# Key pages scored beside the search, and the selection applied as a factor

## What was changed

The pages pieces are split. "Keys" pieces (17) begin beside the index scores and run on beside the search; they take the exponential of the scores of every key, selected or not, and keep it in 16 buffers of their own (`Pall`, bf16). "Values" pieces (17 places for 16 slabs and a tail) follow the search; VectorE multiplies the kept exponentials by a factor of 1 or 0 (`SEL`) and sums them, and TensorE multiplies by the values. The index pieces stand 1.0 groups apart in place of 1.34 up to the end of the scores. All gathers go through four page buffers in one order, and GpSimd's gathers and weight loads are issued in the order of the groups. Index keys and cached keys share two transpose banks. The small tiles of this part lie over the rotation tables now, and the fill of `ones_f` on GpSimd comes after the query stage.

```diff
-    PIECES = [("weights", 0)] + [("scores", j) for j in range(17)] + [("new", 0)]
-    PIECES += [("bracket", j) for j in range(4)] + [("search", k) for k in range(KS)]
-    PIECES += [("pages", n) for n in range(18)] + [("last", j) for j in range(2)]
-            t_piece += 2.68 if PIECES[n_pc][0] == "pages" else 1.34
+    at_index = spread_over(INDEX_PIECES, [3.7 + 1.0 * n_ for n_ in range(18)] + [21.7 + 1.34 * n_ for n_ in range(19)])
+    at_keys = spread_over(KEY_PIECES, [12.2, 16.5, 20.5, 24.2] + [26.5 + 2.2 * n_ for n_ in range(13)])
+    at_values = spread_over(VALUE_PIECES, [54.5 + 2.0 * n_ for n_ in range(19)])
+    pieces_at = [at_index.get(g_, []) + at_keys.get(g_, []) + at_values.get(g_, []) for g_ in range(len(groups))]
...
+            def gather_page(n):
+                src = ck2 if n < 16 else cv2
+                if n < 4:
+                    g.wait_ge(s_ttr, TBN["ki", 4 * n + 3] + 1)
+                elif n < 20:
+                    g.wait_ge(s_ttr, TBN["k", n - 4, 1] + 1)
+                else:
+                    g.wait_ge(s_spv, n - 19)
+                g.indirect_dma_start(out=PG[n % 4], out_offset=None, in_=src,
+                                     in_offset=bass.IndirectOffsetOnAxis(ap=idx16[:, n % 16:n % 16 + 1], axis=0)).then_inc(d_pg[n % 4], 16)
...
-                            ins = v.tensor_scalar(out=NBs[:, :, t], in0=I_all[:, :, t], scalar1=sm5[:, 52 + t:53 + t], scalar2=NEG,
-                                                  op0=ALU.is_lt, op1=ALU.mult)
+                            ins = v.tensor_scalar(out=SEL[:, :, t], in0=I_all[:, :, t], scalar1=sm5[:, 52 + t:53 + t], scalar2=1.0,
+                                                  op0=ALU.is_ge, op1=ALU.mult)
...
-                        v.tensor_tensor(out=Sm.rearrange("p j g (h t) -> p j (g h) t", h=4),
-                                        in0=ps[2][:, 0:256].rearrange("p (j gh t) -> p j gh t", j=8, t=4),
-                                        in1=NBs[:, c * 8:(c + 1) * 8, :].unsqueeze(2).to_broadcast([128, 8, 8, 4]),
-                                        op=ALU.add).then_inc(s_sm, 1)
+                        v.scalar_tensor_tensor(out=Pb[j % 2].rearrange("p j t e -> p (j t) e"),
+                                               in0=Pall[j].rearrange("p j t e -> p (j t) e"), scalar=3.0e38,
+                                               in1=SEL[:, j * 8:(j + 1) * 8, :].rearrange("p j t -> p (j t)").unsqueeze(2).to_broadcast([128, 32, 8]),
+                                               op0=ALU.min, op1=ALU.mult).then_inc(s_pb, 1)
+                        zsum(j, Pb[j % 2].rearrange("p j t e -> p e t j"))
...
-                        ac.activation(out=Pb[c % 2], in_=Sm, func=AF.Exp, scale=SCALE).then_inc(s_pb, 1)
+                    if c >= 0:
+                        ac.wait_ge(s_ss, c + 1)
+                        ac.activation(out=Pall[c].rearrange("p j t e -> p j e t"), in_=ps[4][:, 0:256].rearrange("p (j e t) -> p j e t", j=8, e=8), func=AF.Exp,
+                                      scale=SCALE).then_inc(s_pe, 1)
```

More of the change, by code:

```diff
@@ L98, in build_program @@
     ONES = sb([128, 128], BF16)
+    o_rope = cur[0]
     CONST = sb([128, NCONST_COLS], F32)
@@ L206, in build_program @@
     R7 = Region(o_r3)
-    kiTg = [R7.sb([128, 8, 128], BF16) for _ in range(2)]
-    KTc = [alloc_at(o_r3 + 2048 * j, [128, 4, 2, 128], BF16) for j in range(2)]
-    o_tm = R7.o
+    kiTg = [R7.sb([128, 4, 128], BF16) for _ in range(2)]
+    KTc = [R7.sb([128, 4, 2, 128], BF16) for _ in range(2)]
     tmpi = R7.sb([128, 8, 64], F32)
[L211 to L215, removed]
-    assert R7.o <= o_r3 + 8192
+    assert R7.o <= o_r3 + 8192
+    R8 = Region(o_rope)
+    Pb = [R8.sb([128, 8, 4, 8], BF16) for _ in range(2)]
+    junk_s = R8.sb([128, 4, 132], BF16)
+    ones_f = R8.sb([128, 128], F32)
+    Dw = R8.sb([128, 64], F32)
+    assert R8.o <= o_rope + 17 * 48 * 4
+    Pall = [alloc_at(o_B + 8192 + 512 * c, [128, 8, 4, 8], BF16) for c in range(16)]
     I_all = alloc_at(o_B + 16384, [128, 129, 4], F32)
-    NBs = I_all
+    SEL = I_all
     sm5 = alloc_at(o_B + 16384 + 2112, [128, 64], F32)
@@ L223, in build_program @@
     Pn = R6.sb([128, 2, 16], BF16)
-    Sn = R6.sb([128, 2, 16], F32)
+    Pm = R6.sb([128, 2, 16], BF16)
     Zp = R6.sb([128, 2, 32], F32)
@@ L393, in build_program @@
     KS = 14
-    PIECES = [("weights", 0)] + [("scores", j) for j in range(17)] + [("new", 0)]
-    PIECES += [("bracket", j) for j in range(4)] + [("search", k) for k in range(KS)]
-    PIECES += [("pages", n) for n in range(18)] + [("last", j) for j in range(2)]
[L398 to L403, removed]
-            t_piece += 2.68 if PIECES[n_pc][0] == "pages" else 1.34
-            n_pc += 1
@@ L406, in build_program, with spread_over @@
-    assert n_pc == len(PIECES)
-    pages_group = [next(gi_ for gi_, pc_ in piece_of.items() if pc_ == ("pages", n)) for n in range(18)]
+    INDEX_PIECES = [("weights", 0)] + [("scores", j) for j in range(17)] + [("new", 0)]
+    INDEX_PIECES += [("bracket", j) for j in range(4)] + [("search", k) for k in range(KS)]
+    KEY_PIECES = [("keys", j) for j in range(17)]
+    VALUE_PIECES = [("values", j) for j in range(17)] + [("last", j) for j in range(2)]
+    def spread_over(pieces, times):
+        out, t_group, n_pc = {}, 0.0, 0
+        for gi_, (u_, side_, n_) in enumerate(groups):
+            t_group += CHW[units[u_][2]][1] / 384.0
+            if n_pc < len(pieces) and t_group >= times[n_pc]:
+                out[gi_] = [pieces[n_pc]]
+                n_pc += 1
+        assert n_pc == len(pieces)
+        return out
@@ new lines, in build_program @@
+    at_index = spread_over(INDEX_PIECES, [3.7 + 1.0 * n_ for n_ in range(18)] + [21.7 + 1.34 * n_ for n_ in range(19)])
+    at_keys = spread_over(KEY_PIECES, [12.2, 16.5, 20.5, 24.2] + [26.5 + 2.2 * n_ for n_ in range(13)])
+    at_values = spread_over(VALUE_PIECES, [54.5 + 2.0 * n_ for n_ in range(19)])
+    pieces_at = [at_index.get(g_, []) + at_keys.get(g_, []) + at_values.get(g_, []) for g_ in range(len(groups))]
+    TBN = {}
+    for pcs_ in pieces_at:
+        for what_, j_ in pcs_:
+            if what_ == "scores" and j_ < 16:
+                TBN["ki", j_] = len(TBN)
+            elif what_ == "keys" and j_ < 16:
+                TBN["k", j_, 0] = len(TBN)
+                TBN["k", j_, 1] = len(TBN)
@@ L409, in build_program, with group_of @@
+    def group_of(pc):
+        return next(g_ for g_, pcs in enumerate(pieces_at) if pc in pcs)
+    pool_loads = [(load_groups[l - NF], 0, l) for l in range(NF, 20)]
+    for n_ in range(32):
+        if n_ < 4:
+            g_ = group_of(("scores", 4 * n_ + 3))
+        elif n_ < 20:
+            g_ = group_of(("keys", n_ - 4))
+        else:
+            g_ = group_of(("values", n_ - 19))
+        pool_loads.append((g_, 1, n_))
+    pool_loads.sort()
     TB = (1, 5)
@@ L439, in build_program @@
                                     "ep", "mul", "mix")]
-        s_sp, s_ix, s_sd1, s_wb, s_str, s_skt, s_sdb, s_sch, s_sia, s_bp, s_bm, s_bc = [
-            sem("s_" + n) for n in ("sp", "ix", "sd1", "wb", "str", "skt", "sdb", "sch", "sia", "bp", "bm", "bc")]
+        s_sp, s_ix, s_sd1, s_wb, s_ttr, s_tev, s_sdb, s_sch, s_sia, s_bp, s_bm, s_bc = [
+            sem("s_" + n) for n in ("sp", "ix", "sd1", "wb", "ttr", "tev", "sdb", "sch", "sia", "bp", "bm", "bc")]
         d_ki = [sem("d_ki%d" % j) for j in range(4)]
[L444 to L447, removed]
+        d_pg = [sem("d_pg%d" % j) for j in range(4)]
+        s_ss, s_pe, s_pb, s_spv, s_zp, s_zq, s_n1, s_n2, s_n3, s_n4 = [
+            sem("s_" + n) for n in ("ss", "pe", "pb", "spv", "zp", "zq", "n1", "n2", "n3", "n4")]
         d_wo = [sem("d_wo%d" % j) for j in range(4)]
@@ L642, in _ @@
             load_q(3)
[L644 to L671, removed]
+            g.wait_ge(s_qr, NQ)
+            g.memset(ones_f, 1.0).then_inc(s_sp, 1)
+            for _, is_page, n in pool_loads:
+                if is_page:
+                    gather_page(n)
+                else:
+                    load_f(n)
             g.wait_ge(s_F, len(groups))
@@ L812, in unit_mm @@
                     ins.then_inc(s_F, 1)
-                    if m in piece_of:
-                        sample_mm(*piece_of[m])
+                    for what, j in pieces_at[m]:
+                        sample_mm(what, j)
             def sample_mm(what, j):
@@ L824, in sample_mm @@
                     if j < 16:
+                        t = TBN["ki", j]
                         pe.wait_ge(d_ki[j // 4], 16)
-                        if j >= 2:
-                            pe.wait_ge(s_skt, j - 1)
+                        if t >= 2:
+                            pe.wait_ge(s_tev, t - 1)
                         else:
@@ L840, in sample_mm @@
                             pe.wait_ge(s_sch, j - 1)
-                        pe.wait_ge(s_skt, j)
+                        pe.wait_ge(s_tev, TBN["ki", j - 1] + 1)
```

(103 more changed lines are left out.)

36 lines of the change are left out of this document (13 added, 23 removed).

## The computation

```python
# sample part: 4 new tokens against 16384 cached positions (128 pages of 128 rows)
def index_scores(qi, wi, ki, q_pos, k_pos):
    dots = jnp.einsum("bthd,bld->bthl", qi, ki)
    s = jnp.einsum("bth,bthl->btl", wi, jax.nn.relu(dots))
    return jnp.where(k_pos <= q_pos, s, -inf)

sc = index_scores(qi, wi, concat(cache_kidx[page_table], ki_new), q_pos, arange(L))
_, idx = lax.top_k(sc, 256)               # 256 of the 16388 keys for each query
k_sel, v_sel = take(cache_k ...), take(cache_v ...)
logits = jnp.einsum("btkgd,btnkd->btkgn", q, k_sel) * HEAD_DIM ** -0.5
probs = softmax(logits)
o = jnp.einsum("btkgn,btnkd->btkgd", probs, v_sel)
```

## The kernel as it stood

| | us |
|---|---|
| median of 3 timed runs (1052.87 to 1054.36) | 1053.07 |
| span of the slowest core in the profiled execution | 1045.9 |
| spans of all cores in it | 1036.4 to 1045.9 |
| TensorE busy | 948.9 (91%) |
| VectorE busy | 562.1 (54%) |
| ScalarE busy | 522.9 (50%) |
| GpSimd busy | 181.2 (17%) |

### One profiled run, no edit

The page is one execution under the profiler, slowest core; times in us unless marked ns, Lnnn a source line. Parts: engine busy times, 40 slices in busy tenths (PEclk is TensorE's granted clock), DMA queues, the critical chain, the costliest instruction groups (busy, mean ns, idle before and its releaser), DMA issues.

```text
span 1045.9 us, 19226 instructions; the slowest of 8 cores (1036.4 to 1045.9 us)
## 1 busy us (share of the span) xinstructions
PE 948.9 (91%) x6427; PEld 526.0 (50%) x6494; DVE 562.1 (54%) x1448; ACT 522.9 (50%) x1144; POOL 181.2 (17%) x339
## 2 busy tenths in 40 slices
PE   5688999999999888999999978888889989698999
PEld 2355644444666556677766633333334434243444
DVE  3487766522144576443243439987797888511111
ACT  2498745422332000255654349999998997510000
POOL 1135541100010100022211003330303001120000
PEclk9799999999999999999999989999999999898999
DMA  9979169620243642489999153000000001079553
GB/s 217 292 196 243 48 110 164 123 50 1 35 88 62 101 82 41 80 137 168 175 171 167 36 90 71 1 2 1 1 1 1 1 1 41 1 125 224 155 140 124
DMA packets 27966, 98.48 MB, mean 94 GB/s; under 512 B 6489, under 2 KB 8545, under 8 KB 22113
## 3 DMA queue, kind: packets, MB, share of 16 engines
q0 software_dynamic: 9792, 59.05, 33.9%
q1 hardware_dynamic: 18082, 38.21, 12.1%
HBM read 145.49 MB, written 10.81 MB: 149 GB/s over the span
## 4 chain that ended last, share of the span: by engine, by line
PE 68%; DMA 14%; ACT 7%; DVE 7%; issue 4%; POOL 0%; ACTq 0%; SPq 0%; DVEq 0%; POOLq 0%; another core or an unknown queue 0%
PE ps L810 19%; PE ps L773 12%; PE ps L1034 8%; DMA t<-cache_v,t 6%; PE ps L955 6%; DMA t<-xall 5%; PE ps L984 4%; DMA t<-w_kv 3%; PE ps L967 3%; PE ps L750 3%; PE ps L1009 2%; PE ps L968 2%; ACT t L1624 2%; PE ps L1012 2%; DVE t L1404 1%
## 5 line engine op out<-in xcount | busy, mean ns | idle before, releaser
L810 PE MATMUL ps<-t,t 128*128 128x384 bf16 (+1 forms) x1920 | 296.3, 313 | 0.0
L810 PEld LDWEIGHTS ps<-t,t 128*128 128x128 bf16 x1920 | 185.4, 99 | 92.0 <-issue 3.7
L1624 ACT ACTIVATE t<-ps 128x512 bf16<-128x512 f32 (+1 forms) x304 | 152.0, 570 | 9.8 <-remote 4.5
L1404 DVE TENSOR_SCALAR_CACHE_REDUCE t<-t,t 128x512 bf16<-128x512 f32 (+6 forms) x98 | 151.5, 1546 | 3.5
L955 PE MATMUL ps<-t,t 128*128 128x512 bf16 (+1 forms) x298 | 107.4, 370 | 26.2 <-ACT t L1624 24.7
L773 PE MATMUL ps<-t,t 128*128 128x512 bf16 x562 | 129.3, 379 | 0.7
L1034 PE MATMUL ps<-t,t 128*128 128x512 bf16 x500 | 111.4, 382 | 0.9 <-issue 0.2
L984 PE MATMUL ps<-t,t 128*128 128x512 bf16 (+1 forms) x299 | 106.1, 374 | 5.5 <-DVE t L1423 4.8
L1639 ACT ACTIVATE t<-ps 128x512 bf16<-128x512 f32 x144 | 86.0, 598 | 22.3 <-PE ps L1012 19.2
L1439 DVE TENSOR_TENSOR t<-ps,t 128x512 f32<-128x512 f32 (+1 forms) x36 | 22.8, 635 | 116.1 <-PE ps L1034 93.3
L773 PEld LDWEIGHTS ps<-t,t 128*128 128x128 bf16 x576 | 54.9, 98 | 59.7
(11 more groups left out here) (206 smaller groups left out, 1223.8 us busy)
## 6 DMA issues: line engine op xcount, KB each, us to landing
t<-w_f POOLq DMA_DIRECT2D x20, 1024.0 KB
t<-xall SPq DMA_DIRECT2D x17, 1024.0 KB, 16.2
t<-w_q POOLq DMA_DIRECT2D x4, 2048.0 KB, 18.4
t<-w_out POOLq DMA_DIRECT2D x4, 2048.0 KB, 22.7
t<-xall SPq DMA_DIRECT2D x32, 256.0 KB, 4.4
y_own<-t SPq DMA_DIRECT2D x32, 256.0 KB, 3.1
t<-w_kv POOLq DMA_DIRECT2D x4, 592.0 KB, 22.1
v_own<-t SPq DMA_DIRECT2D x8, 128.0 KB, 4.3
```

The costliest lines, as they stand in the source:

```text
L810: ins = pe.matmul(ps[bk][:, 0:nn], lhsT=Wf[l % NF][:, kt, sub * 128:(sub + 1) * 128], rhs=xnT_own[:, kt, c0:c0 + nn], start=kt == 0, stop= ...
L1404: chain(v.tensor_scalar(out=junk[:, 0:nk], in0=X, scalar1=bis[:, 6:7], scalar2=None, op0=ALU.is_ge, op1=ALU.add, accum_out=bis[:, 7:8]))
L1624: ac.activation(out=Rh[k % 6][:, 0:ncol], in_=ps[(0, 1, 7)[k % 3]][:, 0:ncol], func=AF.Relu)._wait_ge(s_qk, k + 1).then_inc(s_rl, 1)
```

## Measured

The edit saved 0.8% of the run time.

| | before | after |
|---|---|---|
| median of 4 timed runs each, us | 1052.97 (1051.12 to 1054.36) | 1045.19 (1042.53 to 1064.65) |
| ratio, 95% interval | | 0.992 (0.990 to 0.994) |
| span of the slowest core in the profiled execution | 1045.9 | 1043.6 |
| mean span of the 8 cores in it | 1042.1 | 1037.2 |
| stage of the groups, mean of 8 cores | 343.6 (341.9 to 344.9) | 339.1 (337.0 to 341.1) |

What follows compares the result with a forecast made beforehand. TensorE was taken to set the time, busy 146.61 of 150 us from 450 to 600 us, so only filled idle gaps gain. Sum: 1053.1 - 6 (search idle and clock) - 3 (cache_v) + 4 (ScalarE) = 1048 us, range 1041 to 1055.

Steps and rivals of the forecast that it cites:

- Key pieces between the rounds give VectorE time, so about half of the 11.3 idle us comes back.: Beside the search, 350 to 430 us: key pieces' TensorE work between rounds lets more counts finish in time, recovering about half the idle time.
- term of 6 us: Beside the search: about half of TensorE's 11.3 idle us back plus some 1 us of the clock, together 6 us gained.
- Some 1 us from the clock.: Beside the search, where the clock is 0.94 and 0.93 in two of three stretches: some 1 us gained.
- The waits for cache_v, 3.4 us, go: 3 us.: Value matmuls, where DMA engines are 0.86 busy: with the loads spread, their 3.4 us of waits should go, gaining 3 us.
- ScalarE costs 4 us through late evictions.: Key pieces, about 5 us of ScalarE work each, ahead of evictions delay VectorE's gate product and next count: 4 us lost.
- The factor and the sums on VectorE have room.: Beside the value pages: VectorE has room for the factor and the sums; no cost was put on it.

## Looking back

### Why the prediction was right in direction and wrong in its main term

**Outcome.** Forecast were 1048 us in a range of 1041 to 1055; measured were 1045.19 us, 0.992 (0.990 to 0.994) of the time before, so the kernel is faster, by less than 1%. The main cause of the gain is that the bracket and the 14 rounds of the search stand 6 to 7 groups earlier, since the score pieces ahead of them are 1.0 groups apart in place of 1.34. With this alone, in the kernel before, TensorE's waits for bracket and counts fell from 12.0 to 5.6 us, and the stage of the groups (first to last start of its matmuls, mean of 8 cores) from 343.6 to 336.6 us, about 1 us of it the clock's, where the whole change reached 339.1. The second cause is slower demand for value pages, and the new form of the selection gives part of both back through ScalarE.

**"Key pieces between the rounds give VectorE time, so about half of the 11.3 idle us comes back."** This step failed. 3.6 us did come back, but not from the key pieces. With the exponentials stored in the scores' order (position, head, query) in both, the kernel with the key pieces beside the search waited 5.8 us for the counts, and the one with 13 of them behind it 5.4 us. The pieces do what was forecast behind VectorE's blocks of convolution work, where they took 2.7 us out of two waits. But they put 3.1 us into two others, where ScalarE's work for them delays a group product of VectorE that a count stands behind. (A piece is 1.05 us of transposes and 0.55 us of matmuls on TensorE, where 0.9 and 0.4 were forecast.) The waits come from VectorE's order of work: a block of some 4.7 us stands in front of a count. Before, bracket and search met three such blocks (waits of 3.1, 2.2 and 2.2 us right behind them); from their earlier places they meet two. As much again came from short waits where a single group of 276 rows (2.0 us) lay between two rounds, three times before and not once from the earlier places. The diff showed the new spacing of the index pieces, and the sum had no term for it. That the term of 6 us is near what these waits and the clock gave back (4.8 and 0.9 us in the stage) is luck.

**"Some 1 us from the clock."** Not shown. The slowest core was granted 0.86 and 0.93 in two of the three stretches from 350 to 430 us, against 0.94 and 0.93 before. Over the whole stage the clock took a mean of 3.4 us before and 2.6 and 2.3 us in two executions of the changed kernel, but between 0 and 5.1 us from core to core, and 3.4 us again in the changed kernel with the exponentials in the scores' order.

**"The waits for cache_v, 3.4 us, go: 3 us."** Right. They were 2.8 us in the mean of the cores and none is left. The kernel before with its page pieces 2.95 groups apart in place of 2.68, and nothing else, kept 0.4 us of them and had a stage of 340.4 us, 3.2 us less, 2.2 us of it idle time. Spacing alone does nearly all of it; four buffers and a new order of gathers weren't needed for that.

**"ScalarE costs 4 us through late evictions."** The sign held, and the mechanism in part; the size was close by luck, since one term was mis-sized and another was missing. The wait that grew isn't the one that was named: ahead of VectorE's gate product waits for ScalarE fell from 49.9 to 45.6 us, and ahead of its first convolution product 17.1 us of them are new. TensorE waited 3.0 us for ScalarE directly, which had no term. And the exponential was put at 0.42 us and took 1.30 us, as it writes its results in the order (position, query, head) while it reads them in (position, head, query). With the results kept in the order of the scores it took 386 ns, the value matmuls that read them 170 in place of 193 ns, and the stage 335.2 us, 3.7 us less. For this the Trainium skill, SBUF — State Buffer, section "Door 1: The DMA port swizzle", has a rule: SBUF has lines of 16 bytes, and an access that crosses to a new line pays a penalty. The rows fit: in the changed layout neighbouring queries lie 8 bf16 elements, 16 bytes, apart. That these lines are the mechanism is the word of the Trainium skill, not shown by a run. The Trainium skill, ScalarE: Activation LUTs, section "What ACT_TABLE_LOAD costs", gives an activation with immediate scale and bias 186 ns + 0.833 ns per element; for 256 elements an estimate by this is 399 ns, which agrees with the 386 ns of the scores' order and is a third of the 1302 ns measured in the other, where the measurement decides.

**"The factor and the sums on VectorE have room."** Right: from 450 to 600 us TensorE was busy 149.99 of 150 us.

**The sum.** TensorE's waits account for the stage's 4.5 us (means of 8 cores). Those for bracket and counts fell from 12.0 to 7.2 us, those for cache_v from 2.8 us to none, and those for ScalarE rose from none to 3.1 us. The busy time stayed at 328.8 us: the slower value matmuls took 1.6 us more, against 0.9 us less lost to the clock, and the rest isn't located. Of the two losses, 1.3 us of the waits for counts and 1.4 us of those for ScalarE go when the exponentials are kept in the scores' order. The 1.6 us that stay are waits for ScalarE's evictions of index keys; what lengthens these was not tested. The timed medians are 7.8 us apart, the mean spans of dies that were granted 0.97 or more of the clock 6.0 us; what lies over the stage's 4.5 to 4.8 us isn't located.

### What to carry to other kernels

When pieces of a serial search stand between groups of an unrelated loop, list the places where their in-order engine has a long block of other work, and the places where the group between two rounds is shorter than a round. Move the search to meet fewer of both; that was worth more here than filling the idle time with other work. If a change moves places and work together, try the places alone in the old kernel first. Price an instruction by its access pattern, not by its element count: the layout of the kept exponentials made ScalarE's instruction three times as long (386 to 1302 ns), and VectorE's product took 418 ns in it and 421 ns in the other.

### What the runs showed that was not expected

- An activation of 128x256 from PSUM to bf16 in SBUF took 386 ns when it wrote runs and 1302 ns when consecutive writes lay 16 bytes apart, 916 ns more for the same elements. The matmuls with 16 moving columns that read in such steps took 193 ns against 169 to 170.
- The search's four waits were 2.27, 0.32, 2.06 and 0.73 us on core 2 of two kernels that share the places of the index pieces and little else of this part: the kernel before with early index pieces, and the changed kernel with the exponentials in the scores' order and 13 key pieces behind the search.
- Cores of one execution of the changed kernel, with the same 10.3 us of idle time in the stage, took 337.0 to 341.1 us for it, in the order of what the granted clock took from them, 0 to 5.1 us.
